# A hybrid decoder layer on 8 cores: the first half's final additions moved from VectorE to accumulating DMAs

## The edit

The first half's part of `final` goes away. VectorE multiplies the four quarters of y2 in place by `final_scale` (32 operations of 128x512), and eight DMAs of 1 MB on Pool's queue add them onto the rows of `out` in DRAM. Two quarters are issued after the load of the third v block, two after the load of the fourth. The bias rows are loaded once the additions of `scr` have landed; what later writes into `mrg` and `xtr` waits for the additions that read them.

```diff
-    x1p = ([xtr[:, 8192:10240].bitcast(F32), scr[:, 10240:12288].bitcast(F32), kvgT[:, 1, :].bitcast(F32), scr[:, 8192:10240].bitcast(F32)],
-           [kvgT[:, 0, :].bitcast(F32), kvgT[:, 1, :].bitcast(F32), kpe_dup[:, :].bitcast(F32)])
+    x1p = [kvgT[:, 0, :].bitcast(F32), kvgT[:, 1, :].bitcast(F32), kpe_dup[:, :].bitcast(F32)]
...
+    out_acc = [dsig("out_added%d" % oq) for oq in range(4)]
...
@@ scalar_program, u_stage
                     e.wait_ge(*group.at("u", blk, g, t))
+                    if blk == 1 and t == 0 and g % 8 == 0:
+                        e.wait_ge(*out_acc[g // 8].at(1))
...
@@ scalar_program, latents
+                        if blk == 1 and t == 0 and what == "lat_q" and c == 0:
+                            e.wait_ge(*out_acc[3].at(1))
...
@@ vector_program
+        def final_rows(oq, half):
+            for n in range(4 * half, 4 * half + 4):
+                y = y2(0, oq, n)
+                ins = e.tensor_scalar(out=y, in0=y, scalar1=final_scale[:, n:n + 1], scalar2=None, op0=ALU.mult)
+            ins.then_inc(*dve_e.inc("final_rows", oq, half))
...
         def v_stage(blk):
+            if blk == 1:
+                for oq in (2, 0, 1, 3):
+                    final_rows(oq, 0)
+                    final_rows(oq, 1)
             for j in range(4):
                 for n in range(NTT):
-                    if blk == 1 and j < 2:
-                        final(0, 8 * j + n)
                     if j == 3 and n == 0:
                         e.wait_ge(*bs_in.at(blk))
                         if blk == 1:
-                            e.wait_ge(*dve_e.at("final", 0, 15))
-                            e.wait_ge(*out_st[3].at(0, 15))
+                            e.wait_ge(*out_acc[2].at(1))
...
@@ pool_program
+        def add_rows(oq):
+            for half in range(2):
+                e.wait_ge(*dve_e.at("final_rows", oq, half))
+                for n in range(4 * half, 4 * half + 4):
+                    e.wait_ge(*x1_out[n % 4].at(0, n))
+                y = y2a[:, oq] if oq < 2 else y2b if oq == 2 else y2c
+                r0 = 512 * half
+                e.dma_start(out=out_d[r0:r0 + 512, oq * 512:(oq + 1) * 512].rearrange("(n p) o -> p n o", p=128),
+                            in_=y[:, 4 * half:4 * half + 4, :], accum_op=ALU.add).then_inc(*out_acc[oq].inc(half))
...
+            elif tag == ("v", 1, 2):
+                add_rows(2)
+                add_rows(0)
+            elif tag == ("v", 1, 3):
+                add_rows(1)
+                add_rows(3)
...
@@ sync_program
             if blk == 1:
-                for k in range(2 * NTT):
-                    final(0, k)
-                    if k == 11:
-                        mixing_bias(1)
+                e.wait_ge(*out_acc[2].at(1))
+                mixing_bias(1)
...
-                e.wait_ge(*group.at("dn", 0, 3, 22, NTT - 1))
-                for k in range(3):
-                    x1_load(0, k)
-                e.wait_ge(*dve_d.at("gate", 0, 3, NTT - 1))
-                x1_load(0, 3)
...
-        e.wait_ge(*out_st[3].at(0, 15))
+        for oq in range(4):
+            e.wait_ge(*out_acc[oq].at(1))
```

More of the change, by code:

```diff
@@ L305, in program @@
     x1_out = [dsig("x1_stored%d" % b) for b in range(4)]
-    x1_in, out_st = ([dsig("%s%d" % (n, b)) for b in range(4)] for n in ("x1_loaded", "out_stored"))
+    x1_in, out_st = ([dsig("%s%d" % (n, b)) for b in range(3)] for n in ("x1_loaded", "out_stored"))
+    out_acc = [dsig("out_added%d" % oq) for oq in range(4)]
     w_in = [dsig("weights%d_loaded" % i) for i in range(3)]
@@ L1074, in final_norm, with final @@
             e.wait_ge(*dve_e.at("rstd", *event))
[L1076 to L1079, removed]
+        def final(k):
+            n, buf = k // 2, x1p[k % 3]
+            e.wait_ge(*x1_in[k % 3].at(k))
             for i in range(2):
                 xq = buf[:, i * 512:(i + 1) * 512]
-                ins = e.scalar_tensor_tensor(out=xq, in0=y2(blk, k % 2 * 2 + i, n), scalar=final_scale[:, n:n + 1], in1=xq, op0=ALU.mult, op1=ALU.add)
-            ins.then_inc(*dve_e.inc("final", blk, k))
+                ins = e.scalar_tensor_tensor(out=xq, in0=y2(1, k % 2 * 2 + i, n), scalar=final_scale[:, n:n + 1], in1=xq, op0=ALU.mult, op1=ALU.add)
+            ins.then_inc(*dve_e.inc("final", k))
+        def final_rows(oq, half):
[3 more added lines that the diff above has]
+            ins.then_inc(*dve_e.inc("final_rows", oq, half))
         def mod_in():
@@ L1431, in down_stage @@
                     if blk == 1 and oq == 3 and n >= 1:
-                        e.wait_ge(*dve_e.at("final", 1, 2 * n - 1))
+                        e.wait_ge(*dve_e.at("final", 2 * n - 1))
                     e.tensor_tensor(out=y2(blk, oq, n), in0=psum["dn", blk, oq, n], in1=gg2c[oq % 2], op=ALU.mult).then_inc(
@@ L1436, in down_stage @@
                         final_norm(1, n, 1)
-                        final(1, 2 * n)
-                        final(1, 2 * n + 1)
+                        final(2 * n)
+                        final(2 * n + 1)
             if blk == 0:
@@ L1536, in gate_row, with x1_rows, x1_load, final @@
             e.dma_start(out=gg_d[sl:sl + 1, :].rearrange("o (k p) -> (o k) p", p=128), in_=grow).then_inc(*gg_out.inc(sl))
-        def x1_rows(blk, k):
-            r0 = blk * NT + k // 2 * 128
+        def x1_rows(k):
+            r0 = NT + k // 2 * 128
             return out_d[r0:r0 + 128, k % 2 * 1024:(k % 2 + 1) * 1024]
[L1542 to L1555, removed]
+        def x1_load(k):
+            e.wait_ge(*x1_out[k // 2 % 4].at(1, k // 2))
+            if k >= 3:
+                e.wait_ge(*out_st[k % 3].at(k - 3))
+            e.dma_start(out=x1p[k % 3], in_=x1_rows(k)).then_inc(*x1_in[k % 3].inc(k))
+        def final(k):
+            e.wait_ge(*dve_e.at("final", k))
+            e.dma_start(out=x1_rows(k), in_=x1p[k % 3]).then_inc(*out_st[k % 3].inc(k))
+            if 1 <= k < 2 * NTT - 2:
+                x1_load(k + 2)
         e.dma_start(out=cols[:, :], in_=cols_d).then_inc(*cols_in.inc())
@@ L1642, in sync_program @@
                     e.dma_start(out=hT[:, n, :, :], in_=h1_d[n].rearrange("p (k q) -> p k q", k=KC)).then_inc(*h1_in[n % 2].inc(n))
-                e.wait_ge(*group.at("dn", 0, 3, 22, NTT - 1))
-                for k in range(3):
-                    x1_load(0, k)
-                e.wait_ge(*dve_d.at("gate", 0, 3, NTT - 1))
-                x1_load(0, 3)
             else:
                 for k in range(3):
-                    x1_load(1, k)
+                    x1_load(k)
                 for k in range(2 * NTT):
-                    final(1, k)
+                    final(k)
         for b in range(4):
             e.wait_ge(*x1_out[b].at(1, 4 + b))
-        e.wait_ge(*out_st[3].at(0, 15))
+        for oq in range(4):
+            e.wait_ge(*out_acc[oq].at(1))
         for b, k in ((1, 13), (2, 14), (0, 15)):
-            e.wait_ge(*out_st[b].at(1, k))
+            e.wait_ge(*out_st[b].at(k))
     with nc.Block() as block:
```

## The program it belongs to

```python
h = rmsnorm(x, pre_norm1_g) * (1.0 + scale1) + shift1
z = h @ w_in                        # u | v | latents | gate_A | gate_B
y_a = gmlp_spatial_gating(gelu(u), gelu(v), gm_ln_g, gm_ln_b, gm_w_s, gm_b_s) @ w_branch_a
y_b = mla_attention(q_lat, kv_lat, k_pe, ...) @ w_branch_b
merged = sigmoid(g_a) * y_a + sigmoid(g_b) * y_b
x = x + gate1 * rmsnorm(merged @ w_out, post_norm1_g)          # "x1" below

h = rmsnorm(x, pre_norm2_g) * (1.0 + scale2) + shift2
up = causal_dwconv(h @ w_up, conv_w, conv_b)
ffn = (silu(gate_h) * val_h) @ w_down
x = x + gate2 * rmsnorm(ffn, post_norm2_g)                     # the final additions
```

## Baseline

| | |
|---|---|
| time, median of 3 runs | 4412.63 us (fastest 4411.82) |
| profiled execution, span of the slowest core | 4417.2 us |
| spans of the eight cores | 4396.0 to 4417.2 us |
| granted TensorE clock, mean of each core | 0.988 to 0.991 |
| PE busy | 4167.5 us, 94% |
| DVE busy | 1728.9 us, 39% |
| ACT busy | 1433.3 us, 32% |
| POOL busy | 113.2 us, 3% |
| DMA queue of Pool (software) | 328.22 MB, 41.0% of 16 engines |
| DMA queues of SyncE (hardware) | 116.78 MB, 8.0% |

### Its profile

One profiled execution on the slowest core, in us unless ns is written; L12 is line 12 of the kernel. 1 busy time (PEld: TensorE's weight loads), 2 busy tenths in 40 slices (PEclk: granted clock), 3 DMA queues, 4 the chain that ended last, 5 costly groups with the idle time before them and its releaser, 6 DMA issues.

```text
span 4417.2 us, 62489 instructions; the slowest of 8 cores (4396.0 to 4417.2 us)
## 1 busy us (share of the span) xinstructions
PE 4167.5 (94%) x22714; PEld 2026.4 (46%) x22714; DVE 1728.9 (39%) x3369; ACT 1433.3 (32%) x2656; POOL 113.2 (3%) x209
## 2 busy tenths in 40 slices
PE   0899998899999999999997999999999999999999
PEld 0444444554444444444443444566544444444444
DVE  0033446754366765520014113433222655555103
ACT  1332334420154444410042102666401544444101
POOL 0000000000000000000000000000000000000000
PEclk9999999999999999999998999999999999999999
DMA  9745854576664563334593332113334643333346
GB/s 200 127 84 102 166 107 92 101 152 111 110 172 82 110 115 77 76 71 84 127 190 100 76 77 55 37 40 71 82 77 86 172 95 77 76 77 65 73 101 172
DMA packets 55656, 448.98 MB, mean 102 GB/s; under 512 B 6176, under 2 KB 6208, under 8 KB 28352
## 3 DMA queue, kind: packets, MB, share of 16 engines
q0 software_dynamic: 25488, 328.22, 41.0%
q1 hardware_dynamic: 29872, 116.78, 8.0%
HBM read 726.99 MB, written 46.19 MB: 175 GB/s over the span
## 4 chain that ended last, share of the span: by engine, by line
PE 86%; DMA 8%; DVE 3%; ACT 2%; issue 2%; DVEq 0%; POOL 0%; SPq 0%; ACTq 0%; POOLq 0%
PE ps L759 27%; PE ps L778 12%; PE ps L556 10%; PE ps L545 10%; PE ps L523 5%; PE ps L709 3%; DMA sb_wslot<-w_ada 3%; PE ps L683 3%; PE ps L666 3%; PE ps L667 2%; PE ps L474 2%; DMA sb_scr<-out 2%; PE ps L591 1%; PE ps L620 1%; PE ps L629 1%
## 5 line engine op out<-in xcount | busy, mean ns | idle before, releaser
L759 PE MATMUL ps<-sb_mrg,sb_wslot 128*128 128x512 bf16 x5632 | 1222.4, 380 | 4.3 <-ACT sb_xtr L1017 2.0
L759 PEld LDWEIGHTS ps<-sb_mrg,sb_wslot 128*128 128x128 bf16 x5632 | 551.9, 98 | 670.9 <-issue 11.7
L556 PE MATMUL ps<-sb_big,sb_wslot 128*128 128x512 bf16 x2048 | 464.7, 380 | 7.8 <-DVE sb_mrg L1237 7.8
L545 PE MATMUL ps<-sb_big,sb_wslot 128*128 128x512 bf16 x2048 | 462.9, 379 | 0.0
L778 PE MATMUL ps<-sb_wslot,sb_big 128*128 128x512 bf16 x2048 | 460.8, 379 | 0.0
L556 PEld LDWEIGHTS ps<-sb_big,sb_wslot 128*128 128x128 bf16 x2048 | 200.7, 98 | 251.1 <-issue 10.7
L778 PEld LDWEIGHTS ps<-sb_wslot,sb_big 128*128 128x128 bf16 x2048 | 200.4, 98 | 241.6
L545 PEld LDWEIGHTS ps<-sb_big,sb_wslot 128*128 128x128 bf16 x2048 | 200.0, 98 | 237.4
L909 ACT ACTIVATE sb_scr<-ps 128x512 f32<-128x512 f32 x128 | 76.5, 597 | 694.2 <-PE ps L545 680.1
L1416 DVE SCALAR_TENSOR_TENSOR sb_xtr<-sb_xtr,sb_cols 128x512 f32<-128x512 f32 x240 | 180.4, 752 | 268.4 <-ACT sb_xtr L1014 260.7
L1013 ACT ACTIVATE sb_xtr<-ps 128x512 f32<-128x512 f32 x240 | 143.4, 597 | 427.8 <-PE ps L759 425.1
(11 more groups left out here) (245 smaller groups left out, 4405.4 us busy)
## 6 DMA issues: line engine op xcount, KB each, us to landing
sb_wslot<-w_up POOLq DMA_DIRECT2D x44, 2048.0 KB, 13.0
sb_wslot<-w_ada POOLq DMA_DIRECT2D x24, 2048.0 KB, 26.1
sb_wslot<-w_down POOLq DMA_DIRECT2D x28, 1408.0 KB, 9.5
sb_wslot<-w_uv POOLq DMA_DIRECT2D x16, 2048.0 KB, 17.8
sb_wslot<-w_ag POOLq DMA_DIRECT2D x16, 2048.0 KB, 14.4
sb_wslot<-w_bg POOLq DMA_DIRECT2D x16, 2048.0 KB, 14.1
sb_scr<-x SPq DMA_DIRECT2D x20, 1024.0 KB, 8.3
sb_wslot<-w_out POOLq DMA_DIRECT2D x8, 2048.0 KB, 15.1
```

What stands on the lines that cost most here:

```text
L545: ins = e.matmul(pg, lhsT=wv[:, kc, 256 + oc * 128:256 + (oc + 1) * 128], rhs=h[:, :, kc, :], start=(kc == 0), stop=(kc == KC - 1))
L556: ins = e.matmul(py, lhsT=wv[:, g, oc * 128:(oc + 1) * 128], rhs=src, start=(g == 0), stop=(g == 15))
L759: ins = e.matmul(out, lhsT=wv[:, kc, c0:c0 + 128], rhs=mrg[:, kc, t * 512:(t + 1) * 512], start=(kc == 0), stop=(kc == KC - 1))
```

## On the chip

Change in run time: -0.44%.

| | before | after |
|---|---|---|
| time, undisturbed executions | 4409.68 to 4414.57 us | 4390.73 to 4395.60 us |
| ratio, 95% interval | | 0.9956 [0.9941, 0.9972] |
| span of the profiled execution, slowest core | 4417.2 us (core 3) | 4392.0 us (core 6) |
| spans of its eight cores | 4396.0 to 4417.2 us | 4374.6 to 4392.0 us |
| PE busy | 4167.5 us, 94% | 4169.4 us, 95% |

On this chip some executions run with one die at a lower clock than the other, so all comparisons here use undisturbed executions, or the cores of the undisturbed die. The kernel became 0.44% faster: about 19 us of 4412 us (12 to 26 us by the interval). TensorE's busy time did not change. What went is idle time.

A forecast was written before the change was run, and what follows sets the result against it. The prediction took TensorE to bound the kernel nearly everywhere. From 4412.6 us it took 26 us for wait and clock and added 2 us of loss: 4389 us, range 4382 to 4418 us.

The forecast's parts named there:

- The main cause: Second half's v stage: TensorE stands still once, its PSUM bank held until Cg, which waits for the first half's row chain; 23.6 us.
- The wait: TensorE's stop for the column sums' PSUM bank in the second half's v stage; predicted to vanish, saving 23.6 us.
- the sum of wait and clock: Second half's v stage: 23.6 us of standstill plus 2.5 us of low clock behind it, together 26 us saved.
- The clock: In the 13.8 us behind TensorE's v-stage gap the clock was 0.82, costing another 2.5 us that would be saved.
- The cost of the additions: Pool's queue: some 9 us per 1 MB, four take 36 us; v and u blocks land in time or cost a few us.
- 2 us of loss: Allowance kept for the eight 1 MB additions delaying weight blocks in Pool's queue: 2 us added to the time.
- The way to a slower kernel: Additions take 14 us or more per 1 MB, u block lands some 37 us late: 4424 us; no separate chance given.
- The order: Pool's queue: the quarter in scr, which Cg needs, is added first, issued about 75 us before TensorE reaches the column sums.

## Review

### Why the prediction was right, and where its sizes were off

It said: TensorE stands still once in the second half's v stage, for 23.6 us, because the bank of the column sums is held until VectorE has made Cg, and Cg waits for the end of the chain that loads, adds and stores the first half's rows. The change takes Cg out of that chain, and the additions fit into Pool's queue. It forecast 4389 us in a range of 4382 to 4418 us; the undisturbed executions took 4390.7 to 4395.6 us.

**The main cause was named.** The kernel became 0.44% faster, about 19 us, because TensorE no longer waits for Cg. The wait was 17.1 to 23.6 us on the eight cores before and is absent after. Before, VectorE began Cg on every core when the chain's last store had landed; the bias rows, which the same chain held back until its twelfth store, had landed 9 to 20 us earlier. The old traffic with all 16 loads and stores, but without the additions and without the hold on Cg, ran in 4388.6 to 4392.6 us, as fast as the change; its v stage took 119.0 us on every core, like the changed kernel's. The bias rows were loaded after the fifth store there, so their delay was gone with the hold, and how the wait divides between the two is not shown. One wait put back into the changed kernel, which delayed the bias rows and so Cg until TensorE stood still for 13 to 23 us, took back the whole gain (4418.4 us).

**The wait was mis-sized.** The prediction took 23.6 us from the profiled execution's slowest core, and with it 26 us for the sum of wait and clock. That core had the longest wait of all, and its execution, with a span of 4417.2 us, was slower than the timed ones of 4409.7 to 4414.6 us. Core by core, in the trace of each kernel ("v stage": from TensorE's first matmul of the second half's v stage to its first of the u stage; "first u group": the first 32 matmuls of the u stage):

| core | 0 | 1 | 2 | 3 | 4 | 5 | 6 | 7 |
|---|---|---|---|---|---|---|---|---|
| before: wait for Cg, us | 18.9 | 18.4 | 18.7 | 23.6 | 17.1 | 18.4 | 17.3 | 21.7 |
| before: v stage, us | 140.0 | 139.6 | 139.9 | 145.2 | 139.1 | 139.7 | 138.9 | 142.9 |
| after: v stage, us | 119.0 | 119.0 | 119.0 | 119.0 | 119.0 | 119.0 | 119.0 | 119.0 |
| before: first u group, us | 8.75 | 8.75 | 8.75 | 7.07 | 7.07 | 8.75 | 7.07 | 8.75 |
| after: first u group, us | 8.75 | 8.75 | 8.75 | 7.07 | 7.07 | 8.75 | 8.75 | 7.07 |
| before: span, us | 4411.7 | 4401.8 | 4403.0 | 4417.2 | 4396.0 | 4410.4 | 4411.9 | 4403.6 |

The mean wait is 19.3 us, and the v stage became 21.7 us shorter in the mean. On core 3 alone it became 26.2 us shorter, which is the prediction's sum: right for that core in that execution, too much for the kernel. The timed executions gained less still. The mean span of all cores on undisturbed dies fell by 18.2 us, from 4399.8 us (104 spans) to 4381.6 us (40 spans). The profiled execution of before was slower than those by 7 us, with a mean of 4406.9 us. So the timed executions probably waited some 3 us less than the table says, but that is an estimate from these means, and no trace shows those executions.

**The clock gave back what was claimed.** The prediction put 2.5 us on it. The granted clock falls in the gap, from 2.4 to 1.2 GHz, and stays low for a while behind it; a share such as 0.58 is a mean of the two levels. Behind the long gap in the kernel before:

```profile
2338.19:2344.00 5.81, 5.81 (x16) 2.12 (x17) 3.60 (x17) 0.00 (x0) 0.00 (x0) 0.58 0.00 0
```

There (1 - 0.58) x 5.81 = 2.4 us were lost. In the table, the v stage less its wait and less the 119.0 us of after leaves 2.1 to 3.0 us on the eight cores before, 2.4 us in the mean. Another low stretch could be taken for the same loss moved elsewhere. In both kernels TensorE waits 3.3 us at the start of the u stage, and on some cores the clock is low behind it. The first u group on core 3 before, where it was not, and on core 6 after, where it was:

```profile
2362.02:2369.09 7.07, 7.07 (x36) 3.28 (x37) 6.34 (x10) 3.19 (x5) 0.00 (x0) 1.00 0.92 197
```

```profile
2333.03:2341.78 8.75, 8.75 (x35) 3.72 (x36) 6.55 (x10) 3.19 (x5) 0.00 (x0) 0.80 0.77 163
```

These two cores alone, the slowest of their kernels, would say that the clock lost 1.7 us anew. But five of the eight cores took 8.75 us before, and five after, so the low clock is not one that the change brought. Core 0 before, in TensorE's timeline:

```profile
2354.94 8.75 PE L523 MATMUL ps<-sb_big,sb_wslot 128*128 128x512 bf16 x32 [3.27 <-ACT sb_big L861]
```

**The cost of the additions was too high.** The prediction took some 9 us for 1 MB and kept 2 us of loss. One addition of 1 MB landed every 5.0 us while the queue held four of them, the weights behind the additions landed at least 14 us before TensorE wanted them on every core, and the kernel without any addition was not measurably faster (4393.9 us). The way to a slower kernel, 14 us for 1 MB, was far from what happened. The two errors of size partly cancelled, and that was luck: the gain was forecast about 7 us too high (26 us against some 19 us) and the loss 2 us too high.

**The order mattered as the prediction said.** It counted on the quarter in `scr` being added first. Added last, it let TensorE wait 7.0 to 12.9 us and cost about 13 us of the 19. The bias rows, issued only then, took 20.3 to 25.4 us there instead of the 10.2 to 12.8 us of the changed kernel, so the late order and the slow load made this wait together.

### What to carry to other kernels

When TensorE stops once for 20 us in a kernel that is otherwise 94% busy, follow the wait back to what the awaited result really needs: here it was not data but memory, held by an unrelated chain of transfers. A kernel with all of the old loads and stores but without that hold was as fast as the new method, so the accumulating DMAs were one way to free the memory and no gain in themselves. That kernel left VectorE's additions out, so whether a full version of it would be as fast is not shown. Take the size of such a wait, and of a low clock behind it, from all cores of the profile, not from the slowest alone, and put the step that others wait for first in its queue.

### What was not expected of the hardware

**Pool's first issue of an addition lasted until VectorE's multiplies had ended.** In the kernel after, on core 6:

```profile
L1091 DVE TENSOR_SCALAR sb_scr<-sb_scr,sb_stat x8: 481/481/486, 2218.5 to 2221.3; 128x512 f32<-128x512 f32 x8
...
L1522 POOL DMA_DIRECT2D out<-sb_scr x2: 1814/6418/11022, 2221.0 to 2231.6; - x2
```

Columns are count, ns min/median/max, first and last start. A multiply takes 481 ns, where the old fused operation of the same size took about 750 ns. The first issue of an addition started at 2221.0 us and lasted 11.02 us, until just after VectorE's last multiply (started at 2230.8 us) had ended; the issues after it, with VectorE idle, took 1.3 to 2.9 us. That this was contention between the two engines is read from the timing, and no run changed the multiplies. It cost nothing here, as the additions had slack. The Trainium skill, "SBUF — State Buffer", section "SBUF: two separate sides", states that GpSimd cannot write the descriptors of its DMAs while VectorE runs an operation in a two-port mode, such as a copy of fp32 within SBUF. The trace fits this, with one issue of 11.02 us beside the multiplies, but no run shows in which mode the multiplies ran.

**The same load of the bias rows took 8.5 to 25 us.** It is 1024 KB in SBUF in every kernel, and the ranges are over the eight cores. With no additions in the queue it took 8.5 to 11.4 us, and beside the additions in the changed kernel 10.2 to 12.8 us. With `scr` added last it was issued after the last addition, beside the u blocks' weights, and took 20.3 to 25.4 us. In the kernel before it took 11.7 to 23.5 us, and with the old loads and stores but without their hold on Cg 19.9 to 24.9 us. With the bias rows delayed by one wait in the changed kernel it took 11.5 to 12.6 us on three cores and 20.6 to 21.1 us on three others. So the wait for Cg became longer than expected in two kernels, that one and the one with `scr` added last. What in the neighbours makes the difference stays open.

**Accumulating added no read to the profile's HBM count.** It fell from 726.99 to 718.60 MB read, by the 8.39 MB of the loads that went, though each addition needs the old value; written stayed at 46.19 MB. Whether the count leaves such reads out stays open. And busy DMA engines cost nothing here: with shares of 0.99 or 0.41 in the same stretch TensorE ran alike.
